# Score matmuls over all 128 rows, and page numbers bounded once, in a two-layer hybrid decoder step

### What does this kernel compute?

```python
# A: forgetting attention, 8 heads of 64
s = einsum('bqhd,bkhd->bhqk', q, k) * 64 ** -0.5
s = s + cq[..., :, None] - ck[..., None, :]
s = where(k_pos <= q_pos, s, -inf)
ya = einsum('bhqk,bkhd->bqhd', softmax(s), v)
# decoding: the same over the pages of a sequence
past_kv = c_fox_kv[page_table].reshape(Bd, P, 2, H_A, DH_A)
# B: an indexer picks 256 keys per query, then attention over those,
# 8 query heads on 2 key heads of 64
idx, valid = _index_topk(qi, wi, ki, q_pos, k_pos, n_top)
yb = _sparse_attend(q, gathered(kv_b, idx), valid)
# C: a causal depthwise convolution (31 taps), LayerNorm, swish
```

### Which lines change?

In `attend`, each head's queries are copied by GpSimd into a tile of 128 partitions (two of them, used in turn) whose other half was set to zero once a stage; the score matmul takes this tile and all 128 rows of the keys' tile, in which the other half holds the other head's keys (in sparse attention the tile holds the same key head in both halves). TensorE waits for a head's copy before the head's first block. The page table is bounded once by VectorE at the start, and `pages` loads the numbers without the check at run time. GpSimd also waits for its own reduction in the decoding slot of forgetting attention.

```diff
+                dv.tensor_scalar(ptab[:, :], ptab[:, :], 0, io["cache_fox_kv"].shape[1] - 1, ALU.max, ALU.min) \
+                    .then_inc(S("init_v"), 1)
...
+                qz = [sb(c, f"{name}_qz{i}", [P, SEQ]) for i in range(2)]
...
                 @block.gpsimd
                 def _(pool):
+                    def query(h):
+                        if h >= 2:
+                            pool.wait_ge(S(f"{name}_sc"), (h - 1) * NT)
+                        pool.tensor_copy(qz[h % 2][head_rows(h), :], qT(h)[:, 0:SEQ]).then_inc(S(f"{name}_qz"), 1)
+                        pool.wait_ge(S(f"{name}_qz"), h + 3)
+
+                    for i in range(2):
+                        pool.memset(qz[i][head_rows(1 - i), :], 0.0).then_inc(S(f"{name}_qz"), 1)
+                    query(0)
+                    query(1)
+                    for h in range(H):
+                        W_.at("pool", pool, (h + 1) * NT, J)
+                        if h + 2 < H:
+                            query(h + 2)
                     W_.end("pool", pool)
...
+                        if b == 0:
+                            pe.wait_ge(S(f"{name}_qz"), h + 3)
...
-                            q, k = qT(h), kT(h)
-                            ins = pe.matmul(sc(j, SEQ)[:, i:i + n], q[:, b * P:(b + 1) * P], k[:, i:i + n],
+                            ins = pe.matmul(sc(j, SEQ)[:, i:i + n], qz[h % 2][:, b * P:(b + 1) * P], kT(h)[:, i:i + n],
                                             start=True, stop=not (last and causal), skip_group_check=True)
...
-                ptab[0:1, n:n + k], engines=(eng.engine,), min_val=0, max_val=io["cache_fox_kv"].shape[1] - 1)
+                ptab[0:1, n:n + k], engines=(eng.engine,), min_val=0, max_val=io["cache_fox_kv"].shape[1] - 1,
+                skip_runtime_bounds_check_because="the table is clamped to the caches' pages before the first load")
...
                         eng.partition_all_reduce(M[:, :], m1[:, :], P, RED.max).then_inc(S("fd_M"), 1)
+                        eng.wait_ge(S("fd_M"), i + 1)
...
-                attend("fx", lambda h: qT[head_rows(h), h // 2, :], lambda h: kT[head_rows(h), h // 2, :],
+                attend("fx", lambda h: qT[head_rows(h), h // 2, :], lambda h: kT[:, h // 2, :],
...
-                attend("sp", lambda h: qT[head_rows(h), h // 2, :], lambda h: kbT[head_rows(h), h // 4, :],
+                attend("sp", lambda h: qT[head_rows(h), h // 2, :], lambda h: kbT[:, h // 4, :],
```

### What did one profiled run look like?

One profiled execution on the slowest core, in us unless ns is written; L12 is line 12 of the kernel. 1 busy time (PEld: TensorE's weight loads), 2 busy tenths in 40 slices (PEclk: granted clock), 3 DMA queues, 4 the chain that ended last, 5 costly groups with the idle time before them and its releaser, 6 DMA issues. The chain is left out here.

```text
span 7340.5 us, 66659 instructions
## 1 busy us (share of the span) xinstructions
PE 5713.4 (78%) x20264; PEld 3462.5 (47%) x20264; DVE 2482.3 (34%) x5048; ACT 1070.2 (15%) x2064; POOL 17.0 (0%) x40
## 2 busy tenths in 40 slices
PE   7677858863698578998996777596618995789999
PEld 3343423542375556664443434145415764566644
DVE  0276450717731111113103664426195211111131
ACT  0011100014121210000000111001241212110000
POOL 0000000000000000000000000000000000000000
PEclk9755579855668568999996556797556575689999
DMA  3156451110001222001122564501100012211011
GB/s 96 43 181 202 153 175 61 18 36 11 12 1 58 78 81 75 35 18 59 51 55 63 190 209 148 185 15 27 37 2 12 1 58 78 81 61 49 18 46 41
DMA packets 505139, 517.34 MB, mean 70 GB/s; under 512 B 232157, under 2 KB 318750, under 8 KB 504696
## 3 DMA queue, kind: packets, MB, share of 16 engines
q1 hardware_dynamic: 431048, 510.89, 21.9%
q10 hardware_dynamic: 73728, 2.13, 0.5%
HBM read 492.84 MB, written 25.17 MB: 71 GB/s over the span
## 5 line engine op out<-in xcount | busy, mean ns | idle before, releaser
L1707 PE MATMUL PS<-xT,wg 128*128 128x344 f32 x2304 | 693.3, 454 | 13.8 <-DMA Y<-in_w_a_dram 13.8
L1707 PEld LDWEIGHTS PS<-xT,wg 128*128 128x128 f32 x2304 | 439.4, 191 | 243.6 <-DMA Y<-in_w_a_dram 14.0
L315 PE MATMUL PS<-pf_w,xT 128*128 128x512 f32 (+3 forms) x1152 | 436.0, 531 | 13.7 <-DMA pf_w<-in_w_in_dram 9.9
L315 PE MATMUL PS<-pi_w,xT 128*128 128x128 f32 (+7 forms) x1440 | 311.3, 370 | 12.3 <-DMA pi_w<-in_w_in_dram 12.3
L874 PE MATMUL PS<-vga,Pda 128*8 128x512 f32 x768 | 169.4, 975 | 187.7 <-DMA vga<-in_cache_fox_kv_dram 185.7
L315 PEld LDWEIGHTS PS<-pf_w,xT 128*128 128x128 f32 (+1 forms) x1152 | 202.7, 202 | 228.8 <-issue 214.6
L1549 DVE SCALAR_TENSOR_TENSOR cv<-uT,cwT,cv 128x1024 f32<-128x1024 f32 x240 | 307.7, 1282 | 6.1
L475 PE MATMUL PS<-kT,qT 64*128 64x512 f32 (+3 forms) x384 | 274.1, 846 | 24.9 <-DVE fx_nc L536 24.9
L475 PE MATMUL PS<-kbT,sqT 64*128 64x512 f32 (+3 forms) x384 | 258.4, 803 | 15.8 <-PEq L111 15.8
L315 PE MATMUL PS<-pu_w,xT 128*128 128x512 f32 (+1 forms) x576 | 256.7, 604 | 10.8 <-DMA pu_w<-in_w_in_dram 10.8
L315 PEld LDWEIGHTS PS<-pi_w,xT 128*128 128x128 f32 (+1 forms) x1440 | 214.0, 198 | 90.9 <-issue 67.4
(11 more groups left out here) (423 smaller groups left out, 7902.9 us busy)
## 6 DMA issues: line engine op xcount, KB each, us to landing
kga<-in_cache_fox_kv_dram SPq DMA_DIRECT2D x384, 256.0 KB, 3.4
vga<-in_cache_fox_kv_dram SPq DMA_DIRECT2D x384, 256.0 KB, 4.2
kgb<-in_cache_fox_kv_dram SPq DMA_DIRECT2D x128, 256.0 KB, 3.7
vgb<-in_cache_fox_kv_dram SPq DMA_DIRECT2D x128, 256.0 KB, 4.0
kvb<-in_cache_dsa_kv_dram SPq DMA_DIRECT2D x256, 128.0 KB
wg<-in_w_in_dram SPq DMA_DIRECT2D x10, 2048.0 KB, 7.9
kp<-in_cache_dsa_idx_k_dram SPq DMA_DIRECT2D x512, 32.0 KB, 1.7
kva<-in_cache_dsa_kv_dram SPq DMA_DIRECT2D x128, 128.0 KB
```

The lines of the kernel that those rows point to most:

```text
L315: ins = pe.matmul(PS[0:r, j % 4, 0:w], xT[:, k, cols(t)], wb[c % 2][:, k, 0:w], start=(k == 0), stop=(k == KT - 1))
L1707: ins = pe.matmul(PS[:, 2 * (j % 4), 0:TC], wg[q % 2][:, k, fs], xT[:, k, ts], start=(k == 0), stop=(k == KT - 1))
```

### How fast was the old version?

| What | Value |
|---|---|
| median of 3 runs | 7414.15 us |
| profiled execution, its own time | 7342.4 us |
| its span | 7340.5 us |
| mean granted TensorE clock | 0.741 |
| TensorE busy | 5713.4 us (78%) |
| VectorE busy | 2482.3 us (34%) |
| ScalarE busy | 1070.2 us (15%) |
| GpSimd busy | 17.0 us |
| projection before forgetting attention, 37 to 320 us: TensorE busy, clock | 229.37 us, 0.88 |
| index stage, layer 1, 1440 to 1710 us: TensorE busy, clock | 171.42 us, 0.53 |

### What was predicted before the run?

The prediction took most of what the change touches to be bound by TensorE. Its terms, 215 + 150 + 100 - 20 = 445 us less than 7414, gave about 6970 us, range 6720 to 7240 us.

### Faster or slower?

The kernel after takes 6619.22 us (median of 10 runs, 6611.08 to 6630.6) against 7413.99 us before (10 runs, 7289.86 to 7433.14).

The account below looks back on a forecast made before the run.

Parts of the forecast that it names:

- Full rows raise TensorE's clock: In the score matmuls, filling the other 64 rows adds no columns or time and brings the granted clock up.
- The size of this in sparse attention: Sparse attention at the high clock: 307 us becomes about 165 and 165 us about 90, together 215 us less.
- Forgetting attention: Its two layers of 590 and 560 us, at clocks 0.53 and 0.57, lose 75 us each, 150 us.
- the two limits that the forecast named: In forgetting attention, DMA and the decode's products on VectorE take over when it is faster; TensorE idles 130 us a layer.
- The page numbers: Dropping run-time checks saves 100 us in the index stage, sparse decoding and the first projection.
- the cost of a check: On SyncE each page number costs at least 147 + 18 ns of checking, 2.6 us per sixteen.
- the index stage: TensorE waits 89 us a layer for pages, part of it SyncE's issue time; 30 us a layer is saved.
- the stages elsewhere: Sparse decoding and the first projection together save 20 us a layer from unchecked page numbers.
- GpSimd's copies: Only the first query copy of a stage is waited for: some 5 us a stage, 20 us added together.

### Why the prediction had the direction and missed the size

**The main cause.** The kernel is 795 us faster by the medians (7413.99 to 6619.22 us) for two reasons that hardly depend on each other, and the one that the forecast took for the smaller was the larger. Page numbers loaded without the check, alone, took the kernel from 7339.91 to 6953.68 us, because the queues that issue the DMAs spend less time ahead of them (4.1 us less per sixteen numbers on SyncE, 1.8 us less per eight on ScalarE); the 128-row score matmuls alone took it from 7339.91 to 7051.03 us, because they raised the granted clock. In the profiled executions the two save 393 and 279 us, and together 688.

**Full rows raise TensorE's clock: right.** The forecast said that filling the other 64 rows with zeros adds no time and brings the granted clock up. Sparse attention ran at 0.69 and 0.51 (mean of its window) in the two layers and runs at 0.99 in both. With the whole change except that each score matmul reads only its own 64 partitions of the copied queries and of the keys, the clock was 0.51 in both layers and the stages took 330.4 and 329.8 us instead of 173.3 and 173.3. So it is the rows, and not the new tile, the copy on GpSimd or the order of waits. Whether they count in the queries' operand, in the keys' or in both was not tried. Before, TensorE was busy in each of 307 us (5608 to 5915 us) and the clock never left 0.50, its 1.2 GHz level. The Trainium skill, TensorE: Matmul & The Clock Gate, Part 1, says that the throttled state is the default and that "activity releases the throttle"; the Trainium skill, Perfetto Trace Analysis, Matmul Optimizations, adds that matmuls should run back to back. This trace doesn't bear that out for matmuls of 64 rows mixed with others: they ran back to back for 307 us and stayed at 0.50.

**The size of this in sparse attention: right, but counted from the wrong base.** The forecast took 215 us off, and the profiled executions show 239; the windows that it counted cover 547 us, and the two stages are 586 us long. It took this gain from a profile of 7342 us, in which the end of one stage had run at the high clock already, and subtracted it from the median, 7414 us, which is 72 us more. The runs of the kernel before scatter over 7257 to 7433 us and those of the kernel after over 6611 to 6654. In the three profiled kernels with 64 rows a sparse attention took 256.3, 275.0, 329.7, 329.8, 330.4 and 330.4 us; in the five with 128 rows each of ten took 173.2 to 173.5 us. So spells at the high clock may be what scatters the runs of the kernel before. The mean granted clock of each run agrees (0.753 in the run of 7257.3 us, 0.742 in that of 7339.9, 0.734 in that of 7412.0), but which stage differed in them is not shown. The difference between the medians is 107 us more than that between the profiles (795 against 688): 72 us because the median before is slower than its profiled execution, and 35 because the profiled execution after, 6654 us, is slower than its median.

**Forgetting attention: right in sum, for a half-right reason.** The forecast took 150 us off, for the clock; the stages gained 162. With the 128-row score matmuls alone they gained only 48 us of it though the clock rose from 0.54 and 0.58 to 0.68 and 0.70, and with the unchecked page numbers alone 89; the other 25 need both. TensorE's busy time fell from 469 to 353 us in layer 1, but it was not what the stage waited for all the time: it still waits 79 us there for the pages of values (90 before), VectorE's work is 351 of 511 us, and DMA's share of the window rose from 0.52 to 0.61. So of the two limits that the forecast named, DMA shows in what TensorE waits for; that VectorE is one was not tested.

**The page numbers: this term failed.** The forecast put 100 us on it: 2.6 us of checking per sixteen numbers, 30 us a layer in the index stage and 20 a layer elsewhere. With this part alone the profiled execution was 393 us shorter, and with the whole change the stages outside both attentions are 287 us shorter. Three things were mis-sized. First, the cost of a check: a load of sixteen with the first DMA behind it went from 5.57 to 1.45 us, 4.12 us less, where the forecast had 2.6 us, the lengths of the two check instructions (147 and 18 ns a number), and called them the least. Second, the index stage: the forecast counted a third of TensorE's 89 us of waiting for pages as the queue's fault, but 16 loads a layer times 4.12 us are 66 us of SyncE's time, and the whole issue of the stage's 256 DMAs in the first layer went from 227.06 to 166.86 us. With the check put back in that stage alone it took 448.3 and 444.8 us against 384.2 and 393.5 without, 58 us a layer, and TensorE's wait went from 30 to 90 us. Third, the stages elsewhere: with the check put back for ScalarE's loads alone, the first projection took 283.2 and 292.3 us against 249.9 and 249.8, 38 us a layer. ScalarE itself spends 58 us a layer less on its 32 loads of eight numbers (2.58 to 0.76 us each). There the queue that issues the pages is also the engine that empties PSUM: its waits labelled "issue" ahead of the evictions were 105.0 and 71.0 us before and 34.9 and 24.0 us after.

```profile
ACT pf_t L338 <- issue: 105.0, 13, 13.5
ACT V L338 <- issue: 71.0, 9, 13.4
```

```profile
ACT pf_t L340 <- issue: 34.9, 4, 9.8
ACT V L340 <- issue: 24.0, 3, 10.1
```

Those are the waits of ScalarE in the first projection before (37 to 320 us) and after (38 to 300 us): "issue" is idle time for which the profile shows nothing that ScalarE waited for. The three stages of sparse decoding, which load 256 numbers a layer, gained 51 us a layer, where the forecast had 20 for them and the first projection together. How much of the 0.26 us per number is the check itself and how much the time between its instructions was not separated: a kernel that was to load each sixteen numbers of the index stage four times, without a check, had the same 128 loads in its trace and the same time, 6626.31 us, so it decides nothing.

**GpSimd's copies: too dear.** The forecast gave them 20 us, 5 a stage, for the first copy of each. A copy takes 1.04 us and later ones are made a head ahead of their use. In forgetting attention TensorE waited for none. In sparse attention it waited for the first: GpSimd sets both halves to zero (1.94 us) and copies the first head once the stage has begun, so TensorE was idle for 10.8 us ahead of its first score matmul and not for 7.9, about 3 us a layer and 6 in all. The first scores of the first layer, before and then after:

```profile
1980.24 1.62 PE L475 MATMUL PS<-kbT,sqT 64*128 64x128 f32 x4 [7.92 <-PEq L111]
```

```profile
1795.77 1.65 PE L493 MATMUL PS<-kbT,sp_qz 128*128 128x128 f32 x4 [10.84 <-POOL sp_qz L457]
```

**The sum.** The forecast of 445 us lacks 350: 187 in the page numbers outside the attentions, 107 between the profiles and the medians, 24 in sparse attention, 12 in forgetting attention, and the 20 that it set against them for the copies, whose few us are in the measured stages already.

### What carries over to other kernels?

Where TensorE shows no idle time and yet half its clock, look at the shape of its matmuls: here the queries of 64 partitions were padded with zeros to 128 and met all 128 rows of the keys' tile, at the same number of columns, and every group of matmuls of the stage, changed or not, ran in 53% to 57% of its time. Count what a queue executes before each DMA, from one issue to the next and not by the lengths of the instructions, and multiply by all the loads: a bounds check of 0.23 to 0.26 us on 2560 numbers was worth 5% of this kernel, because it stood on queues that were waited for. And where the runs of a kernel scatter by 2%, compare the time of the profiled execution with the median before a gain read from it is taken off the median.

### What was not expected of the hardware?

- TensorE was busy without a gap for 307 us and kept the 1.2 GHz level; the same stage with 64 rows reached the high level in some executions and not in others, at no place that repeats (the last 97 us of it in one layer and none in the other of one execution). With 128 rows it went there each time.
- Zeros in half of the rows of one operand, the queries, were enough to hold the high level: 0.99 over 172 us.
- Less waiting did not bring the clock up by itself: in the index stage it was 0.51 to 0.54 with the checks and without, though the stage became 58 us shorter a layer. In the first layer after the change matmuls over 64 rows are still 165 of TensorE's 187 us there (L1017 and L1180); whether full rows would raise this clock too was not tried. The first projection ran at 0.84 to 0.88 with the checks, and without them at 0.88 in one execution (260.0 us) and 0.92 in another (249.9 us).
- The query projection ahead of sparse attention looks longer after the change, 86.5 and 87.0 us against 83.8 and 81.8, though its matmuls were left alone. The table ends it behind the first scores, so the 3 us for which they wait for GpSimd lie in it; the other 2 us of the second layer stay open.
